# Two load queues at the start of a hybrid attention layer, fewer idle products, a fused gate operation

## The diff under test

The second half of the first block's tokens, and key weights 2, 3, 6 and 7 are loaded through ScalarE's queue, ahead of its table load. ScalarE's first squares move behind the first key weights and the low-rank split. The idle products are 16 instead of 28. `min(z, 0) - softlog` is one VectorE instruction instead of two, at the place of the second.

```diff
-WARMING = 28
+WARMING = 16
...
-                if p == 0:
-                    for part, loaded in ((slice(0, KD // 2), xT_first), (slice(KD // 2, KD), xT_loaded[0])):
-                        sp.dma_start(xT_raw_of(p)[:, part, :], xT[0, :, part, :]).then_inc(loaded, 16)
-                        if loaded is xT_first:
-                            sp.dma_start(first_in[:, :], first_small).then_inc(first_loaded, 16)
-                    return
...
-            load_xT(0)
+            part = slice(0, KD // 2)
+            sp.dma_start(xT_first_raw[:, part, :], xT[0, :, part, :]).then_inc(xT_first, 16)
+            sp.dma_start(first_in[:, :], first_small).then_inc(first_loaded, 16)
             load_keys(0)
             sp.dma_start(wa2_raw[:, :], w_a2).then_inc(wa2_loaded, 16)
-            load_keys(2)
             load_keys(4)
-            load_keys(6)
...
+            part = slice(KD // 2, KD)
+            act.dma_start(xT_first_raw[:, part, :], xT[0, :, part, :]).then_inc(xT_loaded[0], 16)
+            for k in (2, 6):
+                act.dma_start(wk_raw[:, k:k + 2, :], w_qk[:, k:k + 2, QK:]).then_inc(wk_loaded[k // 2], 16)
             act.preload_act_table_set("natural_log_exp_and_others")
             turned_hi(0, 0)
             turned_hi(0, 1)
             act.wait_ge(first_loaded, 16)
-            first_squares(0)
             first_weights_hi(0, 2)
             rank_hi(0)
+            first_squares(0)
...
-            def gates_min(p, i=0):
-                part = gates_part(p, i)
-                dve.wait_ge(z_abs, gates_parts(p, i))
-                dve.tensor_scalar(gate[:, part, :], gate[:, part, :], 0.0, None, ALU.min).then_inc(z_min, 1)
-
             def gates_of(p, i=0):
+
                 part = gates_part(p, i)
-                dve.wait_ge(z_min, gates_parts(p, i))
                 dve.wait_ge(z_log, gates_parts(p, i))
-                dve.tensor_tensor(gate[:, part, :], gate[:, part, :], softlog[:, part, :], ALU.subtract)\
-                    .then_inc(gate_done, 1)
+                dve.scalar_tensor_tensor(out=gate[:, part, :], in0=gate[:, part, :], scalar=0.0,
+                                         in1=softlog[:, part, :], op0=ALU.min, op1=ALU.subtract).then_inc(gate_done, 1)
```

More of the change, by code:

```diff
@@ L183, in layer @@
             sem(n) for n in ("a_done", "aT_hi_done", "aT_done", "z_done", "z_ready"))
-        z_abs, z_min, z_exp, z_log, gate_done, gate_hi_done, gate_lo_done = (
-            sem(n) for n in ("z_abs", "z_min", "z_exp", "z_log", "gate_done", "gate_hi_done", "gate_lo_done"))
+        z_abs, z_exp, z_log, gate_done, gate_hi_done, gate_lo_done = (
+            sem(n) for n in ("z_abs", "z_exp", "z_log", "gate_done", "gate_hi_done", "gate_lo_done"))
         r_done, r_summed, decayed = sem("r_done"), sem("r_summed"), sem("decayed")
@@ L1327, in _ @@
                 turned_lo(1, part)
-            gates_min(0, 0)
             gates_of(0, 0)
-            gates_min(0, 1)
             rank_lo(1)
@@ L1342, in _ @@
             decayed_keys(0, 1)
-            gates_min(1, 0)
             rows_lo(0, 1)
             turned_lo(2, 1)
-            gates_min(1, 1)
             gates_of(1, 0)
@@ L1367, in _ @@
             rows_lo(1, 0)
-            gates_min(2)
             add_outer(0, 6)
@@ L1396, in _ @@
                     add_outer(p - 1, c)
-                    if c == 1:
-                        gates_min(p + 1)
                     if c == 3:
```

## The computation

```python
def gla_mixer(h, w_in, w_a2, b_a, norm_g, w_out):
    proj = h @ w_in
    q, k, v, r, a_low = jnp.split(proj, [qk, 2 * qk, 2 * qk + vd, 2 * qk + 2 * vd], axis=-1)
    log_a = jax.nn.log_sigmoid((a_low @ w_a2 + b_a).astype(f32)) / GLA_TAU
    ...
    lc = jnp.cumsum(chunks(log_a, GLA_DK), axis=2)
    lend = lc[:, :, -1:]
    ...
    d_state = jnp.einsum('bcshd,bcshv->bchdv', k * jnp.exp(lend - lc), v)
    ...
    o = o + jnp.einsum('bclhd,bchdv->bclhv', q_fwd, s_prev)
    o = rmsnorm(o.reshape(bsz, seq, GLA_HEADS, GLA_DV), norm_g.reshape(GLA_HEADS, GLA_DV))
    o = o.reshape(bsz, seq, vd) * jax.nn.silu(r.astype(f32))
    return (o @ w_out).astype(h.dtype)

def reference(x, ...):
    hn = rmsnorm(h, norm_mix_g[i])
    h = h + gla_mixer(hn, ...)
    h = h + swiglu_ffn(rmsnorm(h, norm_ffn_g[i]), ffn_w_gu[i], ffn_w_down[i])
    return rmsnorm(h, final_norm_g)
```

## The kernel as it stood

| | |
|---|---|
| time of the profiled execution | 512.0 us |
| span of its slowest core | 510.0 us |
| spans of the 8 cores | 508.6 to 510.0 us |
| TensorE (PE) busy | 499.5 us, 98% |
| VectorE (DVE) busy | 338.7 us, 66% |
| ScalarE (ACT) busy | 285.8 us, 56% |
| idle products on TensorE, x28 | 1.31 to 10.05 us |
| first product on tokens starts | 9.89 us |
| keys of the first block done, third block's load issued | 24.89 us, 24.90 us |

### Profiler output for the unedited kernel

How to read it: one execution, slowest core, us unless ns; L and a number is a source line. 1 busy time by engine, 2 the same in 40 slices (tenths; PEclk the granted TensorE clock), 3 DMA queues, 4 the chain that set the end, 5 groups by cost and what they waited for, 6 DMA issues and landing times.

```text
span 510.0 us, 6404 instructions; the slowest of 8 cores (508.6 to 510.0 us)
## 1 busy us (share of the span) xinstructions
PE 499.5 (98%) x2376; PEld 415.0 (81%) x2376; DVE 338.7 (66%) x566; ACT 285.8 (56%) x470; POOL 23.8 (5%) x24
## 2 busy tenths in 40 slices
PE   8999999999999999999999999999999999999994
PEld 7787878888888888888888888888888888888884
DVE  4888888696969584674544685858556666554554
ACT  5778763737473762344445665755556556544642
POOL 1001120202020200000000000000000000000001
PEclk9999999999999999999999999999999999999999
DMA  8964013231043102263353467666666666777762
GB/s 252 327 231 166 0 60 106 62 104 64 21 146 81 31 22 62 60 159 112 105 144 84 123 179 218 180 193 177 190 185 187 183 183 188 181 183 194 193 161 84
DMA packets 32927, 71.16 MB, mean 140 GB/s; under 512 B 3488, under 2 KB 3744, under 8 KB 32000
## 3 DMA queue, kind: packets, MB, share of 16 engines
q1 hardware_dynamic: 32752, 70.48, 48.0%
q10 hardware_dynamic: 144, 0.26, 0.1%
HBM read 69.68 MB, written 1.05 MB: 139 GB/s over the span
## 4 chain that ended last, share of the span: by engine, by line
PE 91%; DVE 4%; DMA 2%; ACT 1%; issue 1%; POOL 0%; DVEq 0%; ACTq 0%; POOLq 0%
PE ps L586 16%; PE ps L587 16%; PE ps L590 16%; PE ps L394 10%; PE ps L396 10%; PE ps L395 10%; DMA xT_raw<-xT 2%; PE ps L517 2%; PE ps L414 1%; PE ps L407 1%; PE ps L720 1%; PE ps L452 1%; DVE xT_lo L1143 1%; PE ps L431 1%; PE ps L607 1%
## 5 line engine op out<-in xcount | busy, mean ns | idle before, releaser
L1286 DVE SCALAR_TENSOR_TENSOR ring_lo<-ring_raw,first_in,ring_hi 128x512 fp32r<-128x512 f32 x144 | 101.0, 748 | 26.8 <-ACT ring_hi L864 26.1
L864 ACT ACTIVATE ring_hi<-ring_raw,first_in 128x512 fp32r<-128x512 f32 x144 | 96.5, 721 | 36.0 <-DMA ring_raw<-w_vr 10.6
L586 PE MATMUL ps<-ring_hi,hT_hi 128*128 128x512 f32 x176 | 69.6, 395 | 0.0
L587 PE MATMUL ps<-ring_hi,hT_lo 128*128 128x512 f32 x176 | 68.6, 390 | 0.0
L590 PE MATMUL ps<-ring_lo,hT_hi 128*128 128x512 f32 x176 | 54.3, 390 | 0.0
L394 PE MATMUL ps<-key_hi,x_hi 128*128 128x512 f32 x112 | 44.9, 401 | 1.0 <-POOL key_lo L1124 0.8
L1143 DVE TENSOR_TENSOR ring_lo<-ring_raw,ring_hi 128x512 fp32r<-128x512 f32 x44 | 29.5, 691 | 22.7 <-ACT ring_hi L760 22.4
L396 PE MATMUL ps<-wk_hi,xT_lo 128*128 128x512 f32 x112 | 43.8, 391 | 0.0
L394 PE MATMUL ps<-wk_hi,xT_hi 128*128 128x512 f32 x112 | 43.8, 391 | 0.0
L395 PE MATMUL ps<-wk_lo,xT_hi 128*128 128x512 f32 x112 | 43.8, 391 | 0.0
L395 PE MATMUL ps<-key_lo,x_hi 128*128 128x512 f32 x112 | 43.8, 391 | 0.0
(11 more groups left out here) (205 smaller groups left out, 925.0 us busy)
## 6 DMA issues: line engine op xcount, KB each, us to landing
ring_raw<-w_gu SPq DMA_DIRECT2D x88, 256.0 KB, 3.2
ring_raw<-w_down SPq DMA_DIRECT2D x44, 256.0 KB, 3.6
x_stage<-x SPq DMA_DIRECT2D x8, 1024.0 KB, 11.7
ring_raw<-w_vr SPq DMA_DIRECT2D x32, 256.0 KB, 2.8
xT_raw<-xT SPq DMA_DIRECT2D x7, 1024.0 KB, 6.7
ring_raw<-w_out SPq DMA_DIRECT2D x16, 256.0 KB, 3.3
wk_raw<-w_qk SPq DMA_DIRECT2D x4, 512.0 KB, 9.3
ring_raw<-w_qk SPq DMA_DIRECT2D x8, 256.0 KB, 3.0
```

The costliest lines, as they stand in the source:

```text
L586: pe.matmul(ps[:, banks[t], :], l_hi[:, k, tok(t)], w_hi, start=first, stop=False)
L587: pe.matmul(ps[:, banks[t], :], l_lo[:, k, tok(t)], w_hi, start=False, stop=False)
L864: act.activation(ring_hi[slot][:, :], ring_raw[slot][:, :], ACT.Copy, scale=by)\
L1286: dve.scalar_tensor_tensor(out=ring_lo[slot][:, :], in0=ring_raw[slot][:, :], scalar=by, in1=ring_hi[slot][:, :].bitcast(F32), op0=ALU.mul ...
```

## On the chip

The kernel needs nearly the same time, 0.19% more.

The changed kernel takes 513.14 us (median of 22 runs), the kernel before 512.15 us (median of 22): a ratio of 1.0019, 95% interval 1.0013 to 1.0025. It is slower by about 1 us. The profiled execution of the changed kernel took 513.84 us, and its slowest core, core 3, 511.7 us.

What follows compares the result with a forecast made beforehand. TensorE was taken to bound the kernel, working without waits after 66 us, so earlier gains stay: 0.4 us from the second queue plus 0.2 us from the fused instruction make 0.6 us, giving 511.7 us, range 510.3 to 512.8.

Steps and rivals of the forecast that it cites:

- The second queue fills the ramp and brings data 0.4 us earlier: Loads up to 5 us: about 1.4 us of transfer time short; a second queue may win a third, 0.4 us.
- TensorE starts 1 to 1.5 us earlier: Kernel start: with twelve idle products gone, the first product on tokens, before at 9.89 us, comes 1 to 1.5 us earlier.
- The forecast end of the sixteen idle products, 6.8 us: Kernel start: TensorE would be done with its sixteen idle products near 6.8 us.
- A later wait of 0.80 us, TensorE's for GpSimd's key remainder at 41 us, takes up what the start gains or loses: First outer product, 41.15 us: the rest of TensorE's early start only lengthens this 0.80 us wait.
- The fused instruction gives 0.2 us: VectorE at 41.57 us: dropping the 0.41 us separate minimum removes TensorE's following wait for VectorE's copy, gaining 0.2 us.
- The wait of 0.24 us: TensorE's wait for VectorE's copy, just after the separate minimum at 41.57 us; 0.24 us that should go.
- TensorE's wait of 0.90 us at 65.53 us, for VectorE's token split, stays: At 65.53 us: the 0.90 us wait hangs on a chain through ScalarE's logarithm, left unchanged by the fused instruction.
- The way to slower, a gap that brings back the slow start, for 513.6 us: Gap between last idle and first real product brings back slow products; with first tokens later, ends at 513.6 us; slower 0.08.
- all ways to slower: Whole kernel: every outcome in which the change makes it slower, given a chance of 0.08 together.
- The price in the forecast, 1.5 us: TensorE after the idle gap: ten products at the slow start's pace take 3.70 us where 2.2 us would do.

## Looking back

### Why the prediction was wrong

The kernel got 1.0 us slower where 0.6 us faster was forecast. **The main cause is the three loads on ScalarE's queue (half of the first tokens, and key weights 2, 3, 6 and 7): they made the first key weights arrive 1.5 us later on the mean of the cores (10.71 to 12.17 us) and the first tokens 0.6 us later, and with only 16 idle products TensorE then stood still, and on three cores its clock was halved while it had the key products to do.** The fused instruction alone takes the kernel to 511.27 us. The loads on top of it, with ScalarE's new order, cost 0.93 us with 28 idle products (512.20 us), and cutting the idle products to 16 on top of them costs another 0.94 us (513.14 us). With all loads on SyncE's queue, 16 idle products cost only 0.25 us (511.52 us), which is within the noise between such runs. In the profiled executions of the three kernels with 28 idle products no core of 24 had a granted clock below 1.00 between 8 and 25 us; of the three kernels with 16 it was 10 cores of 24.

- *The second queue fills the ramp and brings data 0.4 us earlier.* This is the step that failed. The ramp did fill, from 174 to 221 GB/s between 1.3 and 7 us as the mean of the cores, but what TensorE needed first came later. On core 3 of the changed kernel key weights 2 and 3, from ScalarE's queue, landed at 12.1 us and key weights 0 and 1 at 12.7 us; on core 7 before, key weights 0 and 1 landed at 10.2 us and 2 and 3 at 12.2. The first key weights were split at 12.71 us on the slowest core, against 10.10 to 11.39 us on the eight cores before, and on all eight cores of the changed kernel the first key product started 0.77 or 0.78 us after that split began. After 7 us the rate was lower, 310 and 314 GB/s instead of 332 and 330, so that the 0.27 MB won in the ramp (47 GB/s for 5.7 us) were lost again by 24 us (22 GB/s for 5 us and 16 for 12 us). With key weights 2, 3, 6 and 7 put back on SyncE's queue, the first key weights were there at 8.99 to 11.01 us, and the kernel took 512.02 us. The Trainium skill, "DMA: Bandwidth & Descriptors", section "Issuing engines are not separate DMA queues", says that transfers from several engines run on the same 16 engines and interleave. By that rule what is needed first loses time to what is needed later, and these runs agree: 1.5 us later for the first key weights with the three loads beside them, and none of that with key weights 2, 3, 6 and 7 back in line. The same section says that a second issuing engine saves only the time of issuing. Here the first 7 us moved 47 GB/s more; whether that was time of issuing, no run separates, and by 24 us nothing of it was left.
- *TensorE starts 1 to 1.5 us earlier.* As the mean of the cores the first product on tokens started 0.7 us earlier (9.96 to 9.22 us), but the first key product 1.0 us later (11.99 to 12.95 us), and by 1.2 us at the latest core (12.52 to 13.74 us). With all loads on SyncE's queue and 16 idle products, the five cores that kept the clock began the key products 0.7 us earlier and ended them only 0.1 us earlier, since VectorE's splits of the key weights then set the pace. The forecast end of the sixteen idle products, 6.8 us, was a small slip of its own: the rows it rests on have ten done by 5.00 us and nine in the next 2.00, which makes 6.3 us. They ended at 6.73 to 8.10 us.
- *A later wait of 0.80 us, TensorE's for GpSimd's key remainder at 41 us, takes up what the start gains or loses.* Wrong too: that wait stood only on the core that was profiled as the slowest, and the other seven had none. In the changed kernel the time from the end of the first keys to the end was 482.9 to 483.2 us on all cores, whether those keys were done at 25.57 or 28.75 us. There was no slack for a late start to go into. What did take up an early start lay before that point, in VectorE's splits of the first key weights.
- *The fused instruction gives 0.2 us.* The mechanism was right and the size too small: 0.8 us timed, 0.63 us in the trace of a core that had it in full. The wait of 0.24 us named only a part: start to start, that wait and the slower product behind it were worth 0.53 us.
- *TensorE's wait of 0.90 us at 65.53 us, for VectorE's token split, stays.* It does, to the hundredth.
- *The way to slower, a gap that brings back the slow start, for 513.6 us.* This is what happened, on three cores in the profiled execution, together with the late loads; all ways to slower had been given a chance of 0.08. The price of the low clock alone is read within that execution: from the first key product to the end of the keys it took 13.60 to 13.62 us on five cores, 14.41 and 14.42 us on two of the three and 15.27 us on the third, so 0.8, 0.8 and 1.65 us. The price in the forecast, 1.5 us, was that of a core like the third, and that the total came near 513.6 us is in part luck, as the forecast had late tokens in it but no late key weights, and too small a gain of the fused instruction. The products behind the gap, 12 in 4.90 us, went at the pace of the first ones of the kernel, ten in 3.70 us. The Trainium skill, "TensorE: Matmul & The Clock Gate", section "What's actually happening", has a half-rate state that follows on idleness; the granted clock of 0.50 after the gap agrees, though the length of the gap did not decide which core had it.

What stays open: what ScalarE's new order is worth by itself; and why the clock falls on some cores and not on others with a like gap.

### What to carry to other kernels

Work that keeps TensorE busy while it waits for data is not waste that can be cut until the data are known to be there: its length has to cover the latest core, and here 12 products that cost 2.7 us of an engine's time were worth 0.8 us of clock on two cores and 1.65 us on the latest. A second load queue shares the transfer engines with the first, so what stands at its head is loaded at the expense of what stands at the head of the other. What is needed third doesn't belong there; and even half of what is needed first won nothing there: with only those tokens on it the first tokens came at 7.50 us as the mean of the cores and the kernel took 512.02 us, against 6.49 us and 511.52 us with all loads on one queue. When the slowest of eight cores is what counts, look at the waits of all of them before a wait is booked as slack.

### What the runs showed of the hardware that was not expected

- The length of the gap did not decide whether the clock fell. With all loads on SyncE's queue, it fell after gaps of 1.65 us (cores 0 and 4) and 2.0 us (core 6); in the changed kernel it stayed at 1.00 on core 5, where TensorE had stood still for 3.1 us, and fell on core 3 after 3.3 us and on core 4 after gaps of 0.8 and 1.6 us.
- In the changed kernel the clock did not fall in the gap but later: on core 3 it was 1.00 from 7.0 to 10.4 us, 0.98 to 12.0 us, and 0.50 only from there, while TensorE worked again. With only the tokens on ScalarE's queue it fell inside the gap on cores 0 and 3, 0.1 to 0.2 us before its end.
- With loads on two queues the transfers are slower once both have been used: 310 GB/s from 7 to 12 us and 314 from 12 to 24 us as the mean of the cores, against 332 and 330. With only the 512 KB of tokens on ScalarE's queue it is 309 and 314 GB/s too, though that load has landed by 8.3 us; with all loads back on one queue it is 326 GB/s from 12 to 24 us. What causes it, no run shows.
- The same 16 idle products ended at 6.73 us on core 7 and at 8.1 us on core 4 of one execution.
